# Expert weights loaded as 4 MB pairs of chunks, and TensorE's expert program without a loop

## The edit

The host stores two chunks of an expert beside each other, so that a partition's row of 32 KB is contiguous. From chunk 12 (the first of expert 1) on, one DMA loads two chunks, 4 MB, into one of three pairs of slots and raises the semaphore of the even slot; it waits for TensorE's use of the odd chunk that was there. Expert 0 is still loaded in single chunks, the last chunk but one of all too, and the very last in two halves. TensorE waits once for a pair, and its four groups are written out.

```diff
-    expert = np.empty((NE, EC, P, KT * CW), np.float32)
+    expert = np.empty((NE, EC // 2, P, 2, KT * CW), np.float32)
...
-            expert[e, c] = by_partition(block)
+            expert[e, c // 2, :, c % 2] = by_partition(block)
...
+        slot_pairs = [at(32 * s, 2, KT * CW) for s in range(FF_SLOTS // 2)]
...
-                        else:
+                        elif c % 2 == 0 or early:
                             pe.wait_ge(sem(f"ff_slot{s}"), N(128, 32 * i + 16 * (2 + (c - 8) // 6)))
+                        elif final and i == GE - 1 and c == 11:
+                            pe.wait_ge(sem(f"ff_slot{s}"), 48)
...
                         for k in range(KT):
+                            if final and i == GE - 1 and c == 11 and k == KT // 2:
+                                pe.wait_ge(sem("ff_last"), 16)
...
-            group(0)
-            with pe.Fori(0, NE // GE - 2) as r:
-                group(None, r)
-            group(NE // GE - 1)
+            for g in range(NE // GE):
+                group(g)
...
+            def load_pair(e, c):
+                s = c % FF_SLOTS
+                sp.dma_start(slot_pairs[s // 2], expert_w[e, c // 2]).then_inc(sem(f"ff_slot{s}"), 16)
...
             def wait_used(e, c):
 
-                if c >= 8 and c % 2:
+                if c >= 8:
                     sp.wait_ge(sem(f"d_ready{(c - 8) // 2}"), e + 1)
-                elif c % 2:
+                else:
                     sp.wait_ge(sem("gu_ready"), e * 4 + (c // 2 + 1))
-                else:
-                    sp.wait_ge(sem("ff_used"), e * 6 + (c // 2 + 1))
...
-            for n in range(8, 24):
-                m = n - 8 if n < 14 else n - 6
+            for n in range(8, 12):
+                sp.wait_ge(sem("gu_ready" if n % 2 else "ff_used"), (n - 8) // 2 + 1)
+                load(0, n, n % FF_SLOTS)
+            for n in range(12, 24, 2):
+                m = n - 7 if n < 14 else n - 5
                 wait_used(m // 12, m % 12)
-                load(n // 12, n % 12, n % FF_SLOTS)
-            with sp.Fori(2, NE) as e:
-                for c in range(12):
-                    wait_used(e - 1 if c < 6 else e, (c - 6) % 12)
-                    load(e, c, c % FF_SLOTS)
+                load_pair(1, n % 12)
+            with sp.Fori(2, NE - 1) as e:
+                for c in range(0, 12, 2):
+                    wait_used(e - 1 if c < 6 else e, (c - 5) % 12)
+                    load_pair(e, c)
+            for c in range(0, 12, 2):
+                wait_used(NE - 2 if c < 6 else NE - 1, (c - 5) % 12)
+                if c < 10:
+                    load_pair(NE - 1, c)
+            load(NE - 1, 10, 4)
+            for k0, name in ((0, "ff_slot5"), (KT // 2, "ff_last")):
+                sp.dma_start(slots[5][:, k0:k0 + KT // 2].rearrange("p k n -> p (k n)"),
+                             expert_w[NE - 1, 5, :, 1, k0 * CW:(k0 + KT // 2) * CW]).then_inc(sem(name), 16)
```

More of the change, by code:

```diff
@@ L1007, in load @@
             def load(e, c, s):
-                sp.dma_start(slots[s].rearrange("p k n -> p (k n)"), expert_w[e, c]).then_inc(sem(f"ff_slot{s}"), 16)
+                sp.dma_start(slots[s].rearrange("p k n -> p (k n)"), expert_w[e, c // 2, :, c % 2]).then_inc(sem(f"ff_slot{s}"), 16)
+            def load_pair(e, c):
+                s = c % FF_SLOTS
+                sp.dma_start(slot_pairs[s // 2], expert_w[e, c // 2]).then_inc(sem(f"ff_slot{s}"), 16)
             def load_early(c, dst, k0):
                 n_ = dst.shape[1]
-                sp.dma_start(dst.rearrange("p k n -> p (k n)"), expert_w[0, c, :, k0 * CW:(k0 + n_) * CW])\
+                sp.dma_start(dst.rearrange("p k n -> p (k n)"), expert_w[0, c // 2, :, c % 2, k0 * CW:(k0 + n_) * CW])\
                   .then_inc(sem(f"ff_early{c}"), 16)
             def wait_used(e, c):
-                if c >= 8 and c % 2:
+                if c >= 8:
                     sp.wait_ge(sem(f"d_ready{(c - 8) // 2}"), e + 1)
-                elif c % 2:
+                else:
                     sp.wait_ge(sem("gu_ready"), e * 4 + (c // 2 + 1))
-                else:
-                    sp.wait_ge(sem("ff_used"), e * 6 + (c // 2 + 1))
             for c in range(6):
```

## The computation

```python
def expert_choice_ffn(h, w_router, w_gate, w_up, w_down):
    ...
    aff = jax.nn.softmax((xf @ w_router).astype(jnp.float32), axis=-1)
    gates, idx = lax.top_k(aff.T, cap)
    xe = xf[idx]
    he = jax.nn.silu(jnp.einsum('ecd,edf->ecf', xe, w_gate)) * jnp.einsum('ecd,edf->ecf', xe, w_up)
    ye = jnp.einsum('ecf,efd->ecd', he, w_down) * gates[..., None].astype(xe.dtype)
    out = jnp.zeros_like(xf).at[idx.reshape(-1)].add(ye.reshape(-1, d).astype(xf.dtype))
```

## Where the time went without the edit

| | |
|---|---|
| time, median of 3 runs | 1797.37 us (1796.99 to 1802.09) |
| the profiled execution: its time, its span | 1797.12 us, 1795.3 us |
| TensorE matmul busy | 1560.0 us, 87% of the span |
| TensorE idle ahead of the expert matmuls (L975), ended by a DMA of expert chunks | 105.4 us |
| chain that ended last, PE | 52% of the span |
| chain that ended last, DMA of expert chunks | 31% of the span |
| HBM read | 506.65 MB |
| queue 1 (all that SyncE issues): packets, MB, share of 16 engines | 34272, 489.89, 65.9% |
| queue 0 (GpSimd's): packets, MB, share of 16 engines | 5936, 21.01, 3.5% |
| expert chunk, 2048 KB, issue to landing, median | 25.4 us |

### Its profile

One profiled execution on the slowest core, in us unless ns is written; L12 is line 12 of the kernel. 1 busy time (PEld: TensorE's weight loads), 2 busy tenths in 40 slices (PEclk: granted clock), 3 DMA queues, 4 the chain that ended last, 5 costly groups with the idle time before them and its releaser, 6 DMA issues.

```text
span 1795.3 us, 22496 instructions
## 1 busy us (share of the span) xinstructions
PE 1560.0 (87%) x9269; PEld 925.9 (52%) x9269; DVE 479.0 (27%) x1189; ACT 324.8 (18%) x893; POOL 88.8 (5%) x116
## 2 busy tenths in 40 slices
PE   6997988999999999998999888777878777977776
PEld 4654445455545555555666545444455444544443
DVE  2336666761003555524211110000010000100003
ACT  1336445440001222111110100000000000000001
POOL 0002122110000000100000000000000000000000
PEclk9998999999999999998999999999989999999999
DMA  8234333312431433465799999999999999999995
GB/s 342 94 108 164 106 106 124 134 59 94 187 117 59 188 141 123 168 261 200 318 428 426 429 427 427 427 427 429 426 417 427 427 427 428 427 427 427 428 427 227
DMA packets 40449, 512.91 MB, mean 286 GB/s; under 512 B 4624, under 2 KB 4752, under 8 KB 10528
## 3 DMA queue, kind: packets, MB, share of 16 engines
q1 hardware_dynamic: 34272, 489.89, 65.9%
q0 software_dynamic: 5936, 21.01, 3.5%
q10 hardware_dynamic: 144, 0.59, 0.1%
HBM read 506.65 MB, written 4.82 MB: 285 GB/s over the span
## 4 chain that ended last, share of the span: by engine, by line
PE 52%; DMA 31%; DVE 8%; ACT 6%; issue 2%; SPq 0%; DVEq 0%; ACTq 0%; POOL 0%
DMA arena<-in_expert_chunks 31%; PE psum L975 17%; PE psum L651 7%; PE psum L407 5%; PE psum L623 5%; PE psum L418 4%; ACT arena L1265 3%; PE psum L815 2%; PE psum L707 2%; PE psum L430 1%; ACT arena L1277 1%; PE psum L699 1%; PE psum L458 1%; DVE arena L1668 1%; PE psum L923 1%
## 5 line engine op out<-in xcount | busy, mean ns | idle before, releaser
L975 PE MATMUL psum<-arena 128*64 128x256 f32 x6144 | 708.7, 386 | 138.0 <-DMA arena<-in_expert_chunks 105.4
L975 PEld LDWEIGHTS psum<-arena 128*64 128x64 f32 x6144 | 442.0, 138 | 398.1 <-DMA arena<-in_expert_chunks 149.5
L2075 DVE TENSOR_TENSOR arena<-arena,psum 128x256 f32<-128x256 f32 x64 | 26.9, 421 | 704.8 <-ACT arena L1426 704.8
L407 PE MATMUL psum<-arena 128*128 128x384 f32 x512 | 168.9, 487 | 2.8 <-ACT arena L1184 2.8
L407 PEld LDWEIGHTS psum<-arena 128*128 128x128 f32 x512 | 96.2, 190 | 68.6 <-issue 3.3
L651 PE MATMUL psum<-arena 128*128 128x384 f32 x384 | 129.4, 491 | 0.0
L418 PE MATMUL psum<-arena 128*128 128x512 f32 x288 | 128.0, 600 | 0.0
L1426 ACT ACTIVATE arena<-psum 128x256 f32<-128x256 f32 x64 | 24.6, 384 | 563.4 <-PE psum L975 563.4
L1434 ACT ACTIVATE arena<-psum 32x256 f32<-32x256 f32 x126 | 47.3, 375 | 276.4 <-PE psum L975 275.3
L651 PEld LDWEIGHTS psum<-arena 128*128 128x128 f32 x384 | 72.5, 193 | 46.9 <-issue 3.0
L418 PEld LDWEIGHTS psum<-arena 128*128 128x128 f32 x288 | 55.8, 195 | 69.3 <-issue 68.5
(11 more groups left out here) (273 smaller groups left out, 1137.1 us busy)
## 6 DMA issues: line engine op xcount, KB each, us to landing
arena<-in_expert_chunks SPq DMA_DIRECT2D x191, 2048.0 KB, 25.4
arena<-in_mixer_chunks SPq DMA_DIRECT2D x40, 2048.0 KB, 8.3
arena<-cs_rows POOLq DMA_DIRECT2D x24, 512.0 KB, 4.9
arena<-in_h_cm POOLq DMA_DIRECT2D x8, 256.0 KB, 3.1
out_state<-arena POOLq DMA_DIRECT2D x8, 256.0 KB, 2.5
arena<-in_x_cm SPq DMA_DIRECT2D x1, 1536.0 KB, 8.6
arena<-in_expert_chunks SPq DMA_DIRECT2D x1, 1536.0 KB, 31.7
arena<-in_x_sample POOLq DMA_DIRECT2D x1, 1024.0 KB, 6.7
```

The lines of the kernel that those rows point to most:

```text
L407: mm = pe.matmul(b[:, 0:NTOK], w[:, k, ct * P:(ct + 1) * P], src[:, k, :], start=k == 0, stop=k == KT - 1)
L975: mm = pe.matmul(psum[HALF * q:HALF * (q + 1), bank, 0:2 * P], src[:, k0 + k, :], w_k[:, 2 * P * q:2 * P * (q + 1)], start=bool(opens and ...
```

## Timing with the edit

Change in run time: -0.21%.

The changed kernel takes 1796.54 us in the median of 22 runs (1793.61 to 1799.24), the kernel before 1800.01 us in 22 runs (1796.08 to 1804.4). The ratio is 0.9979, 95% interval 0.9972 to 0.9986: 3.8 us faster (2.5 to 5.0); the medians lie 3.5 us apart. The forecast was +0.9 us, no gain. Each ratio in this document is against runs of the kernel before that were made beside it: their median was 1799.01 us for the first four experiments and 1798.61 us for the last two.

A forecast was written before the change was run, and what follows sets the result against it. The prediction took DMA transfers to bind from about 895 to 1771.65 us. Start +3.6, tail +2.5, rate -4.5 and loop -0.7 summed to +0.9 us, giving a forecast of 1798 us, range 1789 to 1804.

The forecast's parts named there:

- The rate: Expert loads: half of 16 completion packets a chunk go, saving 0.02 to 0.03 us a chunk over 178 chunks, -4.5 us.
- the way to faster: Expert loads: data packets also halve at 32 KB, rate rises over 1%, 1788 us or less; chance of faster 0.24.
- The price of 0.04 us a packet: Expert loads: cost of a packet, about 0.04 us, estimated by setting queue 0 against queue 1 in the page.
- The way to slower: Expert loads: completion packets cost nothing beside data, leaving +5.4 us or a little more, 1803 us; chance of slower 0.23.
- The start: Near 890 to 895 us: pair with chunk 14 waits for chunks 8 and 9, half of 7.13 us more, +3.6 us.
- nothing wins it back: After the start: the +3.6 us stays lost, since TensorE catches up before 1000 us.
- The tail: Last expert: chunks 8 and 9 land together, chunk 10 waits until about 7.4 us after the pair, +2.5 us.
- the halved last chunk buys nothing: End of the last expert: halving the last chunk gains nothing, as chunk 11 waits for TensorE anyway.
- the missing loop: Near 1320 us: without TensorE's loop the transfers' dip (0.93 share) goes, -0.7 us.
- slack stays: Slot pairs: a pair is freed some 8 us behind its landing and needed 19.6 us behind it.
- The sum: Whole kernel: 3.6 + 2.5 - 4.5 - 0.7 = +0.9 us; within 0.3% had chance 0.53.

The follow-up runs named there:

- the first four experiments: Kernel before without loop, 1797.49 us; changed kernel with each pair as two transfers, 1805.02 us, with 16 KB rows, 1802.41 us, with single chunks at both ends, 1795.92 us.
- the last two: Kernel before with each 2 MB chunk as 256 rows of 8 KB, 1812.1 us; changed kernel with TensorE's loop put back, 1804.99 us.

## Review

### Why the prediction was wrong

The main cause of the measured outcome: the paired chunks are read in data packets of 32 KB instead of 16 KB, and each packet saved is worth about 9 ns on each DMA engine, which from about 900 us to the end of the loads are busy but for short pauses. With 4 MB transfers of 16 KB rows and all else as in the changed kernel, the kernel took 1802.41 us, 1.0019 of the kernel before; with 32 KB rows it takes 0.9979 of it. That 7 us gain is partly eaten by waiting in pairs, and 3.8 us are left. The transfers bind from about 895 us to the end of the loads, as forecast.

**The rate, the step that failed.** The prediction held that half of the completion packets go and that this brings 4.5 us; that the data packets halve too stood in it only as the way to faster, not in its sum. With completions halved and rows of 16 KB kept, a chunk took 4.940 us, and with all completions kept (each pair as two transfers of 2 MB) 4.939 us, so the halved completions brought nothing that the runs show. The gain came from the data packets: from 4.940 to 4.902 us a chunk over 178 chunks is 6.8 us. The price of 0.04 us a packet, which the prediction drew from the page's rows of two queues with different kinds of transfers, was too high by four. Laying each 2 MB chunk of the kernel before out as 256 rows of 8 KB doubled the data packets and gave 9 ns each (5.020 against 4.947 us a chunk; 1812.1 us, 1.0068 of the kernel before). A price four times too high, put on the 8 completion packets a chunk and not on the 64 data packets that also go, gave 4.5 us where 6.8 us came: two errors that partly cancel, and it is luck that the forecast of 1798 us lies so near the measured 1796.54 us. The way to slower (completions cost nothing, 5.4 us over the kernel before) describes the run with 16 KB rows, which was 3.4 us over (1.6 to 5.2). The way to faster had the right mechanism and the wrong size: over 1% and 1788 us or less were forecast, and the rate rose by 0.7 to 0.8%.

The stretches of 200 us from 1100 to 1300 us run at 421, 427 and 430 GB/s with 8, 16 and 32 KB rows. The Trainium skill, DMA: Bandwidth & Descriptors, section Where 436 GB/s comes from, states a ceiling of 435.2 GB/s; the three rates agree with it in that they stay below. By that ceiling, an estimate, still longer rows could bring at most 1.2%. By the measured 9 ns and the 4 data packets that a chunk still has on each engine it is at most 0.04 us of 4.9 us, 0.7%.

**The start.** The forecast was 3.6 us, since the first 4 MB transfer waits for TensorE's use of two chunks (8 and 9 of expert 0) where the 2 MB transfer waited for one. The pause of the transfers near 895 us grew from about 3.5 us to 7.3 us, (428 less the GB/s of each 5 us window from 890 to 900 us) x 5 / 428 summed. In landings it is about 3 us: with 4 MB transfers of 16 KB rows the last pair of expert 3 was used 1067.08 - 863.54 = 203.5 us behind chunk 2 of expert 0. In the kernel before, the last chunk of expert 3 landed about one chunk behind the last but one, 1059.34 + 4.95 - 863.62 = 200.7 us. The mechanism held. That "nothing wins it back" was not confirmed: with the first four chunks of expert 1 and chunks 8 and 9 of the last expert loaded singly again, the lead was 2.5 us at the end of expert 3 and 1.4 us near the end, a new pause of about 1 us stood at 905 us, and the whole took 1795.92 us, no measurable gain over the changed kernel.

**The tail.** The forecast was 2.5 us, since chunks 8 and 9 of the last expert land together. From the start of chunks 6 and 7 of the last expert to the combine ahead of its last chunk it is 20.36 us; before, from the start of chunk 7 at 1756.70 us to the combine at 1775.33 us, 18.63 us: 1.7 us. The reason was wrong in part: with chunks 8 and 9 loaded singly the tail was still 20.00 us, since TensorE starts chunks 6 and 7 together and is behind from there. That the halved last chunk buys nothing was right: its matmuls follow the combine without a wait for a transfer, at 1777.27 us.

**The loop and the slack.** The forecast was -0.7 us for the missing loop, and that slack stays: a pair of slots would be free long before its next load was due. Without pairs the first is near: in the kernel before, the loop removed alone gave 1797.49 us, ratio 0.9998 (0.9986 to 1.001), and the dip of the transfers behind the loop's turn was gone. With pairs the loop is no side matter: put back into the changed kernel it gave 1804.99 us, 1.0049 of the kernel before (1.003 to 1.0068). TensorE's late restart (matmuls stop at 1317.1 us and go on in earnest at 1327.3 us) left the DMA engines with 9.6 us less work. With six single slots the same restart cost 1.1 us. So the slack did shrink, and the two parts of the change belong together. It is thin even without the loop: behind the combine that ends the third group the changed kernel pauses again, as its window row shows (DMA share 0.73, some 1.8 us of transfers):

```profile
1560.00:1565.00 5.00, 5.00 (x50) 3.33 (x48) 0.42 (x1) 0.39 (x1) 0.00 (x0) 1.00 0.73 275
```

With pairs and the loop TensorE stood 4.14 and 5.21 us right behind the loop's turn. The last data that it waited for came at 1318.13 us, so 3.1 us of the first gap and the whole second one are explained by no data wait; without the loop TensorE stood 1.05 us there. The Trainium skill, Runtime: NRT & Kernel Launch, section Instruction fetch mechanics, says that a taken branch out of the fetched window makes the engine wait for the target page; the trace is in line with it, and does not show the fetch itself.

**The sum.** Start +3, tail +1.7, stretch between (4.902 - 4.947) x 178 = -8.0 us: -3.3 us, against 3.8 us faster as measured (2.5 to 5.0). Of the -8.0 us, the 32 KB rows are 6.8 us and the loop's pause the rest.

Open is why the single chunks at the ends did not keep their lead, and so how much of the price of the ends could be had back. In the profiled run one chunk at the end of expert 3 took 6.55 us instead of 3.67 us and the transfers dipped to 417 GB/s in 1060 to 1100 us, worth 1.2 us, but one trace doesn't show that this is the rule.

### What to carry to other kernels

Where the DMA engines are busy without a break, count the data packets and not the transfers: lay the source out so that each partition's row is as long as the slots allow, and price the gain at packets saved on one engine times the cost of one. Coarser loads take their price in slack: before merging slots, list the longest stretches in which the consumer stands still (loop turns, group ends) and compare each with the transfers still queued when a merged slot is given back. Price both ends of the stretch too, where a merged load starts later and its first half is used later.

### What the hardware showed that was not expected

A data packet costs about 9 ns of its engine beside its bytes, even between packets of 16 and 32 KB: 421, 427 and 430 GB/s with rows of 8, 16 and 32 KB. A completion packet showed no cost in such a stream: 4.939 against 4.940 us a chunk with 16 and with 8 of them for each 2 MB. One of 9 ns would have been too small to see.

Pairs make TensorE's work lumpy, and the granted clock follows. Windows of the changed kernel from 1600 to 1750 us:

```profile
1600.00:1750.00 150.00, 122.60 (x1008) 79.96 (x1006) 8.27 (x23) 11.32 (x30) 0.00 (x0) 0.93 1.01 432
```

The mean granted clock, as a share of 2.4 GHz, is 0.93 there, against 0.99 in the same stretch of the kernel before. After idle gaps of 1.8 to 3.1 us some pairs take 8.5 to 8.8 us instead of 7.13 us, while others after gaps as long do not. Where the transfers bind this cost nothing: from a pair of 8.84 us at 1215.20 us to the pair three further on it is 29.14 us, as elsewhere.
